# A modulation group's weight slabs in slots of their own, an earlier first sum, later mask loads

## What was changed

1. The second group's eight slabs get slots of their own (`ada_ring(1, k)`, the first 32 * T columns of BIG, which are written only later) and semaphores of their own, and GpSimd issues them right behind the first eight without a wait. The third group's slabs wait for the first group's slots.
2. VectorE starts on the first group's slabs as soon as parameters have landed and silu(c) is done; ScalarE computes silu(c) on the parameters alone. The small computation of `lb` and `om` moves behind the modulation of the first two groups.
3. DIRECT goes from 4 to 3, and TensorE adds up the first group (`ada(0, 1)`) before it folds slabs of the second (`ada_direct`).
4. The constants are loaded in two parts: 810 of their 1706 columns early, the seven pair masks (896 columns) behind tiles 1 to 3. The small weights go to the end of this list of loads.
5. Some semaphores are merged, with the same order of waits.

```diff
-DIRECT = 4
+DIRECT = 3
@@ SyncE
             sp.dma_start(par[:, :], params_in).then_inc(sem("params_loaded"), 16)
             sp.dma_start(X[:, :], x_in).then_inc(sem("x_loaded"), 16)
-            sp.dma_start(con[:, :], consts_in).then_inc(sem("consts_loaded"), 16)
-            sp.dma_start(SM[:, :], small_in).then_inc(sem("small_loaded"), 16)
+            early = ccol["pairs"][0]
+            sp.dma_start(con[:, 0:early], consts_in[:, 0:early]).then_inc(sem("consts_loaded"), 16)
             load(0, 0)
             sp.wait_ge(sem("ada_used"), DC)
             for s in range(1, RING):
                 load(s, s)
+            sp.dma_start(con[:, early:], consts_in[:, early:]).then_inc(sem("way_masks_loaded"), 16)
             sp.dma_start(LOW_MASKS, masks_in[:, MASK_LOW:MASK_LOW + PAIR_LEVELS * P])\
                 .then_inc(sem("way_masks_loaded"), 16)
+            sp.dma_start(SM[:, :], small_in).then_inc(sem("small_loaded"), 16)
@@ TensorE, ada_direct
-                    pe.wait_ge(ada_loaded[k], (g + 1) * 16)
+                    pe.wait_ge(second_loaded[k], 16)
                     for m in range(DC):
-                        ins = mm(dst[...], ada_ring(0, k)[:, m * P:(m + 1) * P],
+                        ins = mm(dst[...], ada_ring(1, k)[:, m * P:(m + 1) * P],
@@ TensorE, start
             rms()
             pe.wait_ge(sem("cond_ready"), w.up(sem("cond_ready")))
+            ada(0, 1, PB)
             ada_direct(1, PB[:, 512:])
-            ada(0, 1, PB)
             ada(1, 2, PB[:, 512:], False)
@@ ScalarE, start
             act.wait_ge(sem("params_loaded"), w.up(sem("params_loaded"), 16))
+            fn(coef[:, 0:DC], p("c", 0, DC), ACT.Silu).then_inc(sem("cond_ready"), 1)
+            act.wait_ge(sem("x_loaded"), w.up(sem("x_loaded"), 16))
             act.wait_ge(sem("consts_loaded"), w.up(sem("consts_loaded"), 16))
-            fn(coef[:, 0:DC], p("c", 0, DC), ACT.Silu).then_inc(sem("cond_ready"), 1)
-            act.wait_ge(sem("lb_shifted"), w.up(sem("lb_shifted")))
-            fn(coef[:, 40:48], coef[:, 40:48], ACT.Exp).then_inc(sem("lb_exp"), 1)
-            act.wait_ge(sem("x_loaded"), w.up(sem("x_loaded"), 16))
             rms()
+            act.wait_ge(sem("small_ready"), w.up(sem("small_ready")))
+            fn(coef[:, 40:48], coef[:, 40:48], ACT.Exp).then_inc(sem("small_exp"), 1)
             act.wait_ge(sem("mod_ready"), w.up(sem("mod_ready"), 2))
@@ VectorE, start
             dve.wait_ge(sem("params_loaded"), w.up(sem("params_loaded"), 16))
+            tt(lb, p("hg_lb"), p("hg_lb"), ALU.subtract).then_inc(sem("small_ready"), 1)
+            dve.wait_ge(sem("cond_ready"), w.up(sem("cond_ready")))
+            for k in range(DC):
+                ada_tile(0, k, 0, 0, 0)
+            dve.wait_ge(sem("x_loaded"), w.up(sem("x_loaded"), 16))
             dve.wait_ge(sem("consts_loaded"), w.up(sem("consts_loaded"), 16))
-            (lb and om, then the first group's ada_tile calls, stood here)
+            rms(None, H)
+            for k in range(DIRECT, DC):
+                ada_tile(1, k, 0, first=DIRECT, ring=1)
+            modulate(0, 1, PB)
+            modulate(1, 2, PB[:, 512:])
+            (lb and om, six small instructions, stand here)
             ada(2, LATER)
@@ GpSimd
             for k in range(DC):
                 load_ada(k, 0)
             for k in range(DC):
+                pool.dma_start(ada_ring(1, k), ada_in[1, k]).then_inc(second_loaded[k], 16)
+            for k in range(DC):
                 pool.wait_ge(sem("ada_used"), k + 1)
-                load_ada(k, 1)
-            for k in range(DC):
-                if k < DIRECT:
-                    pool.wait_ge(sem("ada_folded"), k + 1)
-                else:
-                    pool.wait_ge(sem("ada_used"), DC + k - DIRECT + 1)
                 load_ada(k, 2)
```

More of the change, by code:

```diff
@@ L75 @@
     ("ident", P), ("ones", P), ("mean_d", P), ("pick", 24), ("iota", NKEYS), ("iota16", TOPK),
-    ("tri", P), ("strict", P), ("pairs", PAIR_LEVELS * P), ("eps", 2),
+    ("tri", P), ("strict", P), ("eps", 2), ("pairs", PAIR_LEVELS * P),
 ]
@@ L277, in build @@
         ada_loaded = [sem(f"ada_loaded_{i}") for i in range(DC)]
+        second_loaded = [sem(f"ada_second_{i}") for i in range(DC)]
         taken = sem("product_taken")
@@ L606, in ada_direct @@
                 for k in range(DIRECT):
-                    pe.wait_ge(ada_loaded[k], (g + 1) * 16)
+                    pe.wait_ge(second_loaded[k], 16)
                     for m in range(DC):
-                        ins = mm(dst[:, g * DC + m:g * DC + m + 1], ada_ring(0, k)[:, m * P:(m + 1) * P],
+                        ins = mm(dst[:, g * DC + m:g * DC + m + 1], ada_ring(1, k)[:, m * P:(m + 1) * P],
                                  coef[:, k:k + 1], start=k == 0 and m == 0, stop=False, skip_group_check=True)
@@ L740, in peer @@
                     if t == 0:
-                        ins.then_inc(sem("first_scores"), 1)
+                        ins.then_inc(sem("scores_psum"), 1)
                 pe.wait_ge(sem("key_scores"), w.up(sem("key_scores"), TT))
@@ L751, in turn @@
                         ins = nc.tensor.transpose(PA[:, i * P:(i + 1) * P], piece(t, CHOSEN + i), ident)
-                    ins.then_inc(sem("slots_psum"), 1)
+                    ins.then_inc(sem("scores_psum"), 1)
                 def spread_gates(g):
@@ L1348, in peer @@
                 split_high(run, 1)
-                act.wait_ge(sem("first_scores"), layer + 1)
+                act.wait_ge(sem("scores_psum"), w.up(sem("scores_psum")))
                 fn(pieces(0, KEYS, 16), chunks(PA[:, :], P), ACT.Identity).then_inc(sem("key_scores"), 1)
@@ L1365, in take_slots @@
                 def take_slots(t):
-                    act.wait_ge(sem("slots_psum"), w.up(sem("slots_psum")))
+                    act.wait_ge(sem("scores_psum"), w.up(sem("scores_psum")))
                     fn(chunks(slots[:, 0:3 * T])[:, :, t * P:(t + 1) * P], chunks(PA[:, 0:3 * P], P), ACT.Identity)
@@ L1589, in odd_mixer @@
                     if j == 0:
-                        act.wait_ge(sem("lam_sums"), w.up(sem("lam_sums")))
-                        fn(stat[:, 8:10], stat[:, 6:8], ACT.Exp).then_inc(sem("lam_exp"), 1)
+                        act.wait_ge(sem("small_ready"), w.up(sem("small_ready")))
+                        fn(stat[:, 8:10], stat[:, 6:8], ACT.Exp).then_inc(sem("small_exp"), 1)
                         act.wait_ge(sem("gate_psum"), w.up(sem("gate_psum")))
@@ L1614, in odd_mixer @@
                 act.wait_ge(taken, q0 + n)
-                fn(e["r"], e["r"], ACT.Silu).then_inc(sem("gate_silu"), 1)
+                fn(e["r"], e["r"], ACT.Silu).then_inc(sem("gla_gate_ready"), 1)
                 split_high("odd_out", 0)
@@ L1678, in _ @@
                 act.wait_ge(sem("log_a"), w.up(sem("log_a")))
-                fn(a_, la, ACT.Exp).then_inc(sem("lru_a"), 1)
+                fn(a_, la, ACT.Exp).then_inc(sem("lru_part"), 1)
                 fn(m_, la, ACT.Tanh, scale=-1.0)
@@ L1682, in _ @@
                     gate_branch(1)
-                fn(la, la, ACT.Exp, scale=2.0).then_inc(sem("lru_squares"), 1)
+                fn(la, la, ACT.Exp, scale=2.0).then_inc(sem("lru_part"), 1)
                 gate_branch(2 * d)
             for d in range(2):
-                act.wait_ge(sem("mult_square"), w.up(sem("mult_square")))
-                fn(LRU["m"][d], LRU["m"][d], ACT.Sqrt).then_inc(sem("lru_mult"), 1)
+                act.wait_ge(sem("log_a"), w.up(sem("log_a")))
+                fn(LRU["m"][d], LRU["m"][d], ACT.Sqrt).then_inc(sem("lru_part"), 1)
                 gate_branch(3 + d)
@@ L1692, in _ @@
             fn(LRU["y"][:, 0:Y_FIRST * T], LRU["y"][:, 0:Y_FIRST * T], ACT.Gelu_apprx_tanh)\
-                .then_inc(sem("lru_gelu"), 1)
+                .then_inc(sem("lru_part"), 1)
             for j in range(Y_FIRST, DC):
@@ L1822, in add_sums, with ada_tile @@
                     add_chunk(m, PB[:, m * T:(m + 1) * T], gate).then_inc(sem("x_added"), 1)
[L1824 to L1828, removed]
+            def ada_tile(g, k, layer, used=-DIRECT, first=None, ring=None):
+                if ring is None:
+                    dve.wait_ge(ada_loaded[k], g * 16 if first is None else 16)
+                else:
+                    dve.wait_ge(second_loaded[k], 16)
+                dst, cond, ring = ada_sums(layer, g * D, D), coef[:, k:k + 1], layer if ring is None else ring
+                if k > (first or 0):
                     dve.wait_ge(sem("ada_used"), g * DC + (k + used))
-                    ins = stt(dst, ada_ring(layer, k), cond, dst, ALU.mult, ALU.add)
+                    ins = stt(dst, ada_ring(ring, k), cond, dst, ALU.mult, ALU.add)
                 else:
-                    ins = ts(dst, ada_ring(layer, k), cond, None, ALU.mult)
+                    ins = ts(dst, ada_ring(ring, k), cond, None, ALU.mult)
                 ins.then_inc(sem("ada_used"), 1)
@@ L2458, in odd_mixer @@
```

(35 more changed lines are left out.)

## The program it belongs to

```python
mod = silu(c) @ w_ada + b_ada                 # per layer: 6 groups of 1024
shift, scale, gate = mod[0:1024], mod[1024:2048], mod[2048:3072]
h = rms_norm(x) * norm_g * (1 + scale) + shift
z = h @ hg_w_in                               # 1024 -> 5 * 1024, first projection of the network
```

## Where the time went without the edit

| what | value |
|---|---|
| time, median of 3 executions | 3093.68 us (3093.22 to 3098.49) |
| span of the profiled execution | 3087.6 us |
| TensorE busy | 2940.5 us, 95% of the span |
| share of the chain that ended last | PE 81%, DVE 5%, ACT 4%, issue 1% |
| mean granted TensorE clock | 0.967 of full speed |
| first VectorE and ScalarE instructions (after the constants landed) | 10.8 us |
| first slab folded | 14.66 us |
| bytes issued by SyncE at the start | parameters 376.5 KB, X 1024 KB, constants 853 KB, small weights 240 KB, tile 512 KB |
| masks, issued behind tiles 1 to 3 | 448 KB |

### Its profile

The page is one execution under the profiler, slowest core; times in us unless marked ns, Lnnn a source line. Parts: engine busy times, 40 slices in busy tenths (PEclk is TensorE's granted clock), DMA queues, the critical chain, the costliest instruction groups (busy, mean ns, idle before and its releaser), DMA issues.

```text
span 3087.6 us, 57563 instructions
## 1 busy us (share of the span) xinstructions
PE 2940.5 (95%) x19494; PEld 2680.6 (87%) x19494; DVE 2234.2 (72%) x4764; ACT 1632.8 (53%) x3372; POOL 62.4 (2%) x112
## 2 busy tenths in 40 slices
PE   7998899999999999999999999999999999898898
PEld 6887899999887778899999988887898889797896
DVE  5336499888779984649888877776585578655786
ACT  1112557778544443655777854444554257463674
POOL 3000000000001100000000000000000000000000
PEclk8999999999999999999999999999999999997999
DMA  9521455444478853445444455555441145442453
GB/s 385 192 89 36 137 189 170 152 162 141 157 255 311 309 197 112 147 150 187 160 154 158 144 170 190 188 188 182 140 134 52 55 164 174 143 137 69 144 169 122
DMA packets 137685, 502.97 MB, mean 163 GB/s; under 512 B 15312, under 2 KB 15440, under 8 KB 137264
## 3 DMA queue, kind: packets, MB, share of 16 engines
q1 hardware_dynamic: 122544, 445.57, 42.5%
q0 software_dynamic: 14976, 55.19, 4.9%
HBM read 498.60 MB, written 2.10 MB: 162 GB/s over the span
## 4 chain that ended last, share of the span: by engine, by line
PE 81%; DVE 5%; ACT 4%; issue 1%; DVEq 0%; ACTq 0%
PE PB L535 14%; PE PB L536 14%; PE PB L537 14%; PE PA L577 9%; PE PA L579 9%; PE PA L578 9%; PE PA L760 4%; PE PB L525 2%; DVE w_low L2204 1%; PE PA L969 1%; PE PA L1141 1%; PE PA L620 1%; PE PA L648 1%; ACT h_high L1283 1%; ACT w_high L1180 1%
## 5 line engine op out<-in xcount | busy, mean ns | idle before, releaser
L1180 ACT ACTIVATE w_high<-ring 128x512 fp32r<-128x512 f32 x1548 | 961.7, 629 | 854.4 <-PE PA L579 466.7
L2204 DVE TENSOR_TENSOR w_low<-ring,w_high 128x512 fp32r<-128x512 f32 x1548 | 1050.6, 690 | 437.0 <-ACT w_high L1180 422.3
L535 PE MATMUL PB<-h_high,w_low 128*128 128x256 f32 x3792 | 1098.8, 290 | 45.5 <-DVE h_low L1870 36.3
L536 PE MATMUL PB<-h_low,w_high 128*128 128x256 f32 x3792 | 1076.4, 284 | 0.0
L537 PE MATMUL PB<-h_high,w_high 128*128 128x256 f32 x3792 | 1075.5, 284 | 0.0
L535 PEld LDWEIGHTS PB<-h_high,w_low 128*128 128x128 f32 x3792 | 736.9, 194 | 63.8 <-issue 45.8
L536 PEld LDWEIGHTS PB<-h_low,w_high 128*128 128x128 f32 x3792 | 724.8, 191 | 0.0
L537 PEld LDWEIGHTS PB<-h_high,w_high 128*128 128x128 f32 x3792 | 724.3, 191 | 0.0
L577 PE MATMUL PA<-w_low,a_high 128*128 128x512 f32 x1200 | 475.2, 396 | 11.1 <-DVE a_low L2213 10.6
L579 PE MATMUL PA<-w_high,a_high 128*128 128x512 f32 x1200 | 473.4, 395 | 0.0
L578 PE MATMUL PA<-w_high,a_low 128*128 128x512 f32 x1200 | 472.8, 394 | 0.0
(11 more groups left out here) (330 smaller groups left out, 2564.0 us busy)
## 6 DMA issues: line engine op xcount, KB each, us to landing
ring<-tiles SPq DMA_DIRECT2D x842, 512.0 KB, 3.3
BIG<-ada POOLq DMA_DIRECT2D x96, 512.0 KB, 6.7
BIG<-skew POOLq DMA_DIRECT2D x4, 512.0 KB, 4.3
X<-x SPq DMA_DIRECT2D x1, 1024.0 KB, 6.0
skew<-BIG POOLq DMA_DIRECT2D x1, 1024.0 KB, 7.7
out<-X SPq DMA_DIRECT2D x4, 256.0 KB, 2.0
con<-consts SPq DMA_DIRECT2D x1, 853.0 KB, 8.9
BIG<-masks POOLq DMA_DIRECT2D x1, 768.0 KB, 6.4
```

What stands on the lines that cost most here:

```text
L535: mm(dst, lhs_l, high, start=start, stop=False, skip_group_check=True)
L536: mm(dst, lhs_h, low, start=False, stop=False, skip_group_check=True)
L1180: fn(tile_half(w_high, s, b), ring[:, at:at + HALF], ACT.Identity).then_inc(sem("high_ready"), 1)
L2204: tt(tile_half(w_low, s, b), ring[:, at:at + HALF], tile_half(w_high, s, b).bitcast(F32), ALU.subtract).then_inc(sem("low_ready"), 1)
```

## Forecast, written ahead of the run

The prediction took the first projection's start to be set by the second group's last slab and TensorE's 6.97 us of column sums behind it. Savings of 0.4 + 3.5 = 3.9 us gave 3089.8 us, range 3085.8 to 3093.6.

## Measured

Change in run time: -0.21%.

| | before | changed |
|---|---|---|
| median, 12 executions each | 3092.65 us (3089.50 to 3098.49) | 3084.47 us (3082.49 to 3090.73) |
| ratio of times, 95% interval | 1 | 0.9979 (0.9970 to 0.9987) |
| the profiled execution's own time | not recorded | 3090.17 us |
| span of the profiled execution | 3087.6 us | 3088.5 us |
| mean granted TensorE clock in it | 0.967 | 0.965 |

The change makes the kernel faster by 0.21%, which is 6.5 us of 3092.65 (4.0 to 9.3 us by the interval; the two medians differ by 8.2 us, which lies within it). The spans of the two profiles don't show it: the profiled execution of the changed kernel was one of its longest (3090.17 us against a median of 3084.47). So the profiles are read here for the beginning, where the change acts, and the gain is read from the times.

A forecast was written before the change was run, and what follows sets the result against it.

The forecast's parts named there:

- The projection's start: First projection's first matmul, at 44.11 us before: forecast near 40.2 us, with the saving reaching the end unchanged.
- The last slab lands as before: Second group's last slab, awaited by VectorE until 33.52 us before: expected at about 33 us.
- the 0.4 us: Ahead of the first projection: saving forecast from slots of their own and the earlier fold, through the last slab.
- two thirds of the rate: Slab queue's share while both load queues run: 0.275 MB/us, with the DMA engines full at 410 GB/s.
- forecast 1.5: Slab loading: tiles 1 to 3 start some 4.5 us earlier, and a third less rate takes back about 1.5 us.
- the step that failed: Behind the last slab: first group's column sums move ahead, leaving 3.5 us of the 6.97 us there.
- just in time: TensorE's three folds of second-group slabs: from about 24 us they end near 34 us.
- The strongest rival: Slabs lose no bandwidth, folds at full clock: projection near 37 us, 3086.5 us; gain over 0.2% given 0.17.
- 9.8 us for three folds: TensorE's folds ahead of the first projection: 13.05 us for four slabs, 9.8 for three.
- The size: Whole kernel: 3.9 us saved, 0.13%, within the 0.2% band of 6.2 us.

## Review

### Why the prediction was right on the start, wrong on its cause, and short on the time

**Main cause.** The kernel became faster because TensorE folds three slabs of the second modulation group in place of four. TensorE needs 3.46 us for one slab there (10.38 us for three), VectorE 1.28 us. With that one number changed in the kernel before, the first projection started at 41.22 us in place of 44.11 and the ratio of times was 0.9981 (0.9972 to 0.9990); the whole change measured 0.9979 (0.9970 to 0.9987); the whole change with four folds measured 1.0001 (0.9992 to 1.0010). Slots of their own, the earlier first sum, the split and later loads and the new order have, taken together, no effect on the time that could be measured.

**The projection's start: right, in part by luck.** 40.2 us was forecast, 40.47 measured. As forecast, 3.6 us of column sums stood behind the last slab in place of 7; but the part of the change that was to bring this about was not the one that did (below).

**The last slab lands as before: right, its reason half right.** The forecast was that the first sum's earlier end is lost again, because it starts the loads of tiles 1 to 3, which share full DMA engines with the slabs. The sum was done at about 21 us in place of about 25, and the last slab was still folded from 33.62 us (before 33.52), so the 0.4 us that the forecast had for it did not come. With these loads held back, VectorE's sum was ready 2.8 us earlier, so this contention is shown. Its size was off, by a reading: the forecast had the slab queue keep two thirds of the rate while both queues run, since it had moved 2.06 of 3.08 MB from 26 to 33.5 us in the kernel before. But in that kernel the other queue moved nothing from 26 to 28 us, and from 29 to 33.5 us, with both at work, the slab queue had half (253 packets against 246). In the changed kernel both were at work from 26 us on, and it had half of the whole stretch (1.56 of 3.08 MB). With half, loads that start 4.5 us earlier take back an estimated 2.2 us in place of the forecast 1.5, which is enough to use up the 0.4 us. The Trainium skill, "DMA: Bandwidth & Descriptors", section "Queues, rings and completion order", says that a DMA engine takes turns between the queues that have work for it, a packet at a time; the even splits agree with that, 430 and 429 packets from 26 to 33.5 us in the changed kernel and 253 and 246 from 29 us in the kernel before.

**What takes the time out: the step that failed.** The prediction held that the new order takes half of the column sums, 3.5 us, out from behind the last slab, and named the fewer folds only as "just in time". The order alone, put into the kernel before, made the projection start 3.5 us later (47.63 us), since TensorE then waits for the first sum before it begins folding; with the old order put back into the changed kernel, the projection started at most 0.8 us later (41.25 us). What bounds the start is the later of two chains. In the kernel before, TensorE's was 13.05 us of folds and 6.97 us of column sums from 22.49 us on without a gap, while VectorE's sum was ready at 34.99 us: TensorE reached the second group's sums some 4 us after it could have. One fold less takes away most of that: in the changed kernel TensorE's folds end at 35.07 us and VectorE's sum is ready at 35.09. It is also the fold that takes the first group's column sums out from behind the last slab: in the kernel before with three folds alone, in the old order, they ended at 34.75 us, ahead of VectorE's sum (35.84). The strongest rival in the prediction, a start near 37 us, asked for slabs that lose no bandwidth to the tiles and for folds at full clock. The first half gave nothing by itself: with the loads held back VectorE was ready at 32.29 us, and the projection started at 40.74 us all the same; the two halves together were not run.

**TensorE's clock.** The fold of a slab has no fixed price. Windows of the changed kernel: length, TensorE's busy time (matmuls), granted clock, DMA share, GB/s:

```profile
20.00:30.00 10.00, 8.72 (x41) 0.50 1.02 408
30.00:40.00 10.00, 8.64 (x40) 0.50 1.03 409
```

All of it runs at half clock, the lower of the two levels (1.2 of 2.4 GHz). The forecast took 9.8 us for three folds, three quarters of the 13.05 us of before, where the clock was still 0.79 from 21 to 25 us; at half clock they took 10.38 us, and ended at 35.07 us in place of about 34. In a second profile of the kernel before with three folds alone the clock was 1.00 from 20 to 25 us and 0.73 from 25 to 31 us, and the same three folds took 6.94 us. The Trainium skill, "TensorE: Matmul & The Clock Gate", section "LDWEIGHTS (loading the stationary operand)", has the weight load's time go with the number of its columns. All loads in these folds and sums have 128 columns, so no run here shows it. What the rows show is that a product with one moving column takes as long as its load: in the changed kernel's second column sums 16 recorded matmuls, two for each of 8 products, take 3.57 us at half clock, 0.22 us each, and their 16 loads 3.48 us.

**The size: short.** 3.9 us were forecast, 3.64 us came at the start, and 6.5 us (4.0 to 9.3) were measured. The prediction gave a chance of 0.77 to a change within 0.2% and 0.17 to a gain above that; the measured 0.21% lies just above, and its interval (0.13% to 0.30%) covers both. Taken from the 3093.68 us that the forecast of 3089.8 started from, the measured ratio gives 3087.2 us.

The kernel before with three folds alone has the same excess: 2.89 us at the start, 5.9 us (3.1 to 8.7) in time. So the excess, if it is real, goes with the fold too and not with the rest of the change; the lower ends of both intervals lie only just above what came at the start. One part of it is seen. The last feed-forward layer's loop and the steps behind it take 1.8 us less in every kernel with three folds (last section). What remains, about 1 us of either, is inside the intervals and is left open. The profiles can't settle it: from the projection's start to the end of the span the eight profiled executions took 3040.5 to 3048.5 us, that of the changed kernel 3048.0.

### What to carry to other kernels

Where two engines work towards the same point, read for each when it is through and compare: here TensorE came 4 us after VectorE, and one slab moved from the engine that needs 3.46 us for it to the one that needs 1.28 us gave the gain of the whole change, within the intervals. An instruction order that looks shorter behind the last arrival must be followed on its engine from the first instruction, since a wait at the head of the chain moves all of it. Starting a sum earlier gave nothing here: the DMA engines were full, and its end also started the next loads. And a share of a queue is read from a stretch in which both queues are at work from its first microsecond: the two thirds that were read here were a half and a stretch alone.

### What the runs showed of the hardware that was not expected

**A loop far behind the change runs faster.** In the last feed-forward layer the same VectorE instruction, 18 steps apart, and TensorE's next sum over the partitions, with four folds (the changed kernel with DIRECT back at 4):

```profile
2943.32 0.43 DVE L2244 TENSOR_TENSOR BIG<-BIG  x1 [0.27 <-DVE BIG L2236]
...
2997.92 0.43 DVE L2244 TENSOR_TENSOR BIG<-BIG  x1 [0.37 <-DVE BIG L2236]
...
3065.80 1.97 PE L590 MATMUL PB<-con,BIG 128*128 128x128 f32 x16 [1.32 <-DVE BIG L1821]
```

and in the changed kernel:

```profile
2947.59 0.42 DVE L2244 TENSOR_TENSOR BIG<-BIG  x1 [0.27 <-DVE BIG L2236]
...
3001.38 0.42 DVE L2244 TENSOR_TENSOR BIG<-BIG  x1 [0.27 <-DVE BIG L2236]
...
3068.23 1.97 PE L590 MATMUL PB<-con,BIG 128*128 128x128 f32 x16 [1.32 <-DVE BIG L1821]
```

The 18 steps take 54.60 against 53.79 us, and from the first of these rows to the last it is 122.48 against 120.64 us, 1.8 us less for the same work. The other 1.0 us lies behind the 18 steps, where the granted clock falls for a few microseconds in all three profiles with four folds, and in none with three. Windows from 3000 to 3010 us, four folds and then three (length, TensorE's busy time, clock, DMA share, GB/s):

```profile
3000.00:3010.00 10.00, 8.36 (x29) 0.83 0.42 148
...
3000.00:3010.00 10.00, 7.23 (x42) 1.00 0.47 157
```

The five profiles with three folds have the shorter time (120.64 to 120.67 us), the three with four folds the longer (122.44 to 122.48 us), in the old and in the new version of all else. TensorE's program is 16 records shorter with three folds (19478 in place of 19494); whether its length is the cause was not tried.

**TensorE can be 1% slower at full clock.** TensorE from 1900 to 2000 us, in the expert layer's loop (busy time, matmuls, granted clock, DMA), in the changed kernel:

```profile
1900.00:2000.00 100.00, 100.00 (x430) 1.00 0.58 186
```

and in the changed kernel with the tiles held back:

```profile
1900.00:2000.00 100.00, 100.00 (x435) 1.00 0.57 189
```

The changed kernel and the kernel before with the new order alone have 430 matmuls in this stretch, the other six profiles 434 or 435, at clock 1.00 and with no wait that the profile shows. Of the change the two share only the new order, and the two other kernels with that order don't have it, so it isn't the change. Over the work that lies at 1640 to 2131 us in the kernel before, the changed kernel's profile is 3.1 us longer, nearly as much as the start of the projection gained, which is one reason why a single profile can't show a gain of 0.2%. Its cause is open.
